# Feed-forward hidden tiles grouped 6, 5, 5, 6 in place of 6, 6, 5, 5

**Trace summary.** One profiled execution on the slowest core, in us unless ns is written; L12 is line 12 of the kernel. 1 busy time (PEld: TensorE's weight loads), 2 busy tenths in 40 slices (PEclk: granted clock), 3 DMA queues, 4 the chain that ended last, 5 costly groups with the idle time before them and its releaser, 6 DMA issues.

```text
span 2925.5 us, 46737 instructions
## 1 busy us (share of the span) xinstructions
PE 2794.1 (96%) x19569; PEld 2510.9 (86%) x19569; DVE 1881.1 (64%) x3089; ACT 1130.9 (39%) x1790; POOL 32.3 (1%) x32
## 2 busy tenths in 40 slices
PE   6999999999999999999989999999999999999996
PEld 6999998776757899999979999977766588999996
DVE  2675776445766656676666856774366766675677
ACT  3532333323455443333353423333235535432333
POOL 0000000000000000000000000001000000000000
PEclk9999999999999999999999999999999999999998
DMA  8232236103220223233523232351131212233231
GB/s 268 72 93 83 66 91 223 58 15 88 100 94 15 87 75 85 73 86 95 180 89 89 76 94 80 110 162 58 29 119 55 95 30 87 67 92 87 66 86 59
DMA packets 361989, 261.85 MB, mean 90 GB/s; under 512 B 29296, under 2 KB 312244, under 8 KB 361524
## 3 DMA queue, kind: packets, MB, share of 16 engines
q1 hardware_dynamic: 361780, 258.87, 29.1%
HBM read 255.26 MB, written 3.57 MB: 88 GB/s over the span
## 4 chain that ended last, share of the span: by engine, by line
PE 87%; DVE 7%; DMA 2%; ACT 2%; issue 1%; SPq 1%; DVEq 0%; ACTq 0%; PEldq 0%
PE banks L870 19%; PE banks L713 13%; PE banks L833 10%; PE banks L835 10%; PE banks L834 10%; PE banks L799 5%; PE banks L1372 4%; PE banks L1314 1%; PE banks L660 1%; DMA w_slots<-in_ffn_w_gu 1%; PE banks L967 1%; PE banks L1352 1%; PE banks L1335 1%; PE banks L1140 1%; DVE x_res L2212 1%
## 5 line engine op out<-in xcount | busy, mean ns | idle before, releaser
L1416 ACT ACTIVATE w_split<-w_slots 128x1024 fp32r<-128x1024 f32 (+3 forms) x296 | 273.0, 945 | 276.3 <-PE banks L870 216.2
L833 PE MATMUL banks<-t_hi,w_split 128*128 128x320 f32 x1152 | 356.0, 309 | 0.0
L835 PE MATMUL banks<-t_hi,w_split 128*128 128x320 f32 x1152 | 356.0, 309 | 0.0
L834 PE MATMUL banks<-t_lo,w_split 128*128 128x320 f32 x1152 | 356.0, 309 | 0.0
L870 PE MATMUL banks<-hid_hi,w_split 128*128 128x320 f32 x1408 | 327.6, 315 | 11.5 <-DVE x_res L2122 11.3
L713 PE MATMUL banks<-h_mod,w_slots 128*128 128x320 f32 (+1 forms) x1024 | 286.4, 439 | 1.4 <-DMA w_slots<-in_w_in 0.7
L833 PE MATMUL banks<-h_hi,w_split 128*128 128x320 f32 x864 | 267.1, 309 | 0.7 <-DVE ext L2187 0.7
L834 PE MATMUL banks<-h_lo,w_split 128*128 128x320 f32 x864 | 267.0, 309 | 0.0
L835 PE MATMUL banks<-h_hi,w_split 128*128 128x320 f32 x864 | 267.0, 309 | 0.0
L713 PEld LDWEIGHTS banks<-h_mod,w_slots 128*128 128x128 f32 (+1 forms) x1024 | 193.7, 191 | 84.4 <-issue 5.6
L870 PEld LDWEIGHTS banks<-hid_hi,w_split 128*128 128x128 f32 x1408 | 243.6, 192 | 12.9 <-DVE x_res L2122 12.8
(11 more groups left out here) (337 smaller groups left out, 5770.2 us busy)
## 6 DMA issues: line engine op xcount, KB each, us to landing
w_slots<-in_ffn_w_gu SPq DMA_DIRECT2D x176, 512.0 KB, 5.1
arena<-in_w_mod SPq DMA_DIRECT2D x26, 2048.0 KB, 9.3
w_slots<-in_ffn_w_down SPq DMA_DIRECT2D x192, 192.0 KB, 2.6
w_slots<-in_w_mod SPq DMA_DIRECT2D x8, 2048.0 KB, 8.7
w_slots<-in_w_in SPq DMA_DIRECT2D x6, 2048.0 KB, 8.1
w_slots<-in_ffn_w_down SPq DMA_DIRECT2D x64, 128.0 KB, 2.5
w_slots<-in_w_out SPq DMA_DIRECT2D x4, 2048.0 KB, 8.7
w_slots<-in_w_in SPq DMA_DIRECT2D x6, 1024.0 KB, 6.1
```

What stands on the lines that cost most here:

```text
L833: mm(out, WQL[:, w, j], xhi[:, j], start=fresh and j == 0, stop=False, skip_group_check=True)
L834: mm(out, WQH[:, w, j], xlo[:, j], start=False, stop=False, skip_group_check=True)
L835: ins = mm(out, WQH[:, w, j], xhi[:, j], start=False, stop=j == PAIRS - 1, skip_group_check=True)
L1416: return nc.scalar.activation(out, in_, func, **kw)
```

**Old kernel.**

| what | value |
|---|---|
| time, median of 3 | 2930.05 us (2929.97 to 2930.3) |
| profiled execution, its time | 2927.29 us |
| profiled execution, its span | 2925.5 us |
| TensorE matmul busy | 2794.1 us (96%) |
| VectorE busy | 1881.1 us (64%) |
| ScalarE busy | 1130.9 us (39%) |
| DMA mean | 90 GB/s |
| mean granted TensorE clock | 0.986 of full |

**Task.**

```python
def swiglu(h, w_gu, w_down):
    gate, up = jnp.split(h @ w_gu, 2, axis=-1)
    return (jax.nn.silu(gate) * up) @ w_down

# in trunk_layer, for each of the two feed-forward blocks
x = layer_norm(ALPHA * x + 0.5 * gate * swiglu(modulate(x, shift, scale), w_gu, w_down), ln_g, ln_b)
```

**Modification.** The middle of the list of group sizes: the second group has five tiles instead of six, the fourth and last has six instead of five. There are still 22 tiles, 32 down jobs and the same matmuls in each block. The last group's down jobs begin at the same index in the list of jobs, 46 of 54.

```diff
-GROUPS, FG, PLAIN = (6, 6, 5, 5), 6, 4
+GROUPS, FG, PLAIN = (6, 5, 5, 6), 6, 4
```

**Outcome.** Run time stayed within half a per cent, down by 0.40%.

| | before | after |
|---|---|---|
| time, median | 2930.07 us (5 runs, 2929.97 to 2931.09) | 2918.15 us (5 runs, 2916.56 to 2918.91) |
| ratio | 1 | 0.9960, 95% interval 0.9948 to 0.9972 |
| profiled execution, time and span | 2927.29 and 2925.5 us | 2918.91 and 2917.1 us |
| TensorE matmul busy | 2794.1 us | 2795.0 us |
| mean granted clock | 0.986 | 0.985 |

The kernel is 11.9 us faster by the medians, 8.4 us by this pair of traces. The forecast was 2922.2 us with a range down to 2918.5 us: the direction is as forecast, the gain is larger and the time lies just under the range.

The account below looks back on a forecast made before the run. TensorE was taken to bound the feed-forward blocks except at their ends. Four blocks at 1.76 us plus about 0.9 us for the clock gave 8 us less, likeliest 2922.2 us, range 2918.5 to 2926.

Parts of the forecast that it names:

- The main cause: VectorE's fixed stretch after m = 4 idles TensorE up to 6.0 us; larger jobs inside it gain 1.76 us per block.
- The block that ends on a weight load: The block at 1448 ends on a load triggered at m = 5; gain about 1.76 us, two jobs' growth.
- Between m = 0 and m = 4 and in the second group I expect no new wait: There VectorE's work for a short job was taken to be well under 4.40 us, so no wait is added.
- The clock term: At m = 7 in three blocks: clock up gains up to 2 us, down costs up to 1.76; 0.3 us each taken.
- the forecast's danger: Low clock at another moment in block ends, over more matmuls: 3 us each in three blocks, 2931 to 2937 us.

**Why the gain was forecast too small.**

**The main cause, as forecast.** After output tile m = 4 of the last group VectorE centres four pairs of tiles and adds squares before it takes up the next down result. This takes 12.8 to 13.9 us from one residual add to the next, in every trace with the full centring, with any group sizes. TensorE has two down jobs in hand and then waits. With six tiles in the last group those jobs last 5.28 in place of 4.40 us, and 1.76 us of matmul work moves into each wait. TensorE's waits at the ends of the four blocks fell by 1.75 us each: the longest from 6.0 to 4.2 us, and in the other three blocks, where the wait is in two pieces, the first piece from 2.7 to 1.0 us twice and from 2.1 to 0.3 us. Times four blocks this is 7.04 us of the 11.9 us measured. Two runs show that it is this. Shortening the second group alone, with a last group still of five, left the time as it was (2930.09 against 2929.27 us). And with the centring cut to a few columns, so that VectorE's stretch was 4.6 us shorter, the change of order was worth 2.6 in place of 11.9 us.

**The block that ends on a weight load: right.** For the second feed-forward block, whose end waits for weights of the next stage and not for the last down job, the forecast was about 1.76 us. Each order was traced twice, and the two pairs of traces gave 1.71 and 1.96 us.

**"Between m = 0 and m = 4 and in the second group I expect no new wait": true, but an old wait went away.** In the second group nothing was lost: from a block's first residual add to that of m = 0 in the last group it is 6.16 us less in every block of both pairs of traces, which is 7.04 less the 0.88 us by which m = 0 grew. The old wait lay between m = 0 and m = 4: the residual adds were 20.76 us apart in the first block of before, where the second block, with the same work there, has 19.75. The chain of waits of the kernel before has its cause: weights of 128 KB that took 6.61 us to land beside two loads of 2 MB (median over the kernel 2.5 us), and VectorE splits them ahead of the residual add:

```profile
455.35 6.61 DMA w_slots<-in_ffn_w_down
...
461.98 0.85 ACT w_split L1416
...
462.92 0.96 DVE w_split L1972
463.88 1.06 DVE x_res L2122 x3
```

Jobs of 5.28 us hide this: the adds are 23.26 us apart in all three blocks with such loads, in both traces. They grew by 12.64 us over four blocks where 14.08 was forecast, so 1.4 us were gained in the first pair of traces, and 0.3 us in the second. It is a delay that differs from execution to execution. The last group cut to four tiles shows the same from the other side: the delays grew and the kernel became 15.9 us slower, not 7.

**The clock term, mis-sized; this is the step that failed.** The forecast knew two cases: the clock stays up, and a block gains up to 2 us more, or it falls as before, and the last job m = 7 grows by up to 1.76 us. It allowed 0.3 us a block, 0.9 in all. Neither case came. The clock fell in every block of both traces of the new order, but it was back sooner, and over the three blocks the 36 matmuls of m = 7 lost less to it than the 30 before. Against the full rate (29 starts of 0.1467 us and a last matmul of 0.309 us, 4.56 us; 5.44 us for 36) the last jobs of the three blocks lost 1.65, 2.77 and 2.15 us before and 1.65, 1.55 and 1.66 us after: 1.7 us gained. In the second pair, with 7.06, 7.41 and 6.78 us before and 7.07, 6.85 and 7.09 us after, it is 2.9 us. The last block shows it; the granted clock is the third number from the end. First the kernel before, whose m = 7 begins at 2891.71, then the kernel after, whose m = 7 begins at 2882.95:

```profile
2889.40:2896.20 6.80, 4.49 (x17) 4.49 (x18) 6.37 (x12) 1.50 (x3) 0.00 (x0) 0.50 0.01 2
2896.30:2898.40 2.10, 2.10 (x15) 1.84 (x13) 0.19 (x1) 0.00 (x0) 0.00 (x0) 1.00 0.00 0
```

```profile
2883.30:2886.60 3.30, 3.30 (x14) 3.30 (x13) 3.08 (x6) 1.04 (x2) 0.00 (x0) 0.50 0.02 5
2886.70:2890.10 3.40, 3.33 (x23) 3.06 (x21) 0.99 (x2) 0.02 (x1) 0.00 (x0) 1.00 0.00 0
```

The lower level lasted 6.8 us before and 3.4 us after. Over all traces with the full centring and a last group of five, in the three blocks that end on m = 7 and without the one whose wait was filled, it lasted 6.8 us in nine cases of eleven and 3.4 us in two; with a last group of six it was 3.4 us in six of six. With the wait of the last block filled by 26 small matmuls of constants, in the old order, the clock stayed at 1.00 and the 30 matmuls of m = 7 took 4.7 us in place of 6.7, which shows that the idle wait is what lowers it. That the wait's length sets how long the lower level lasts is argued from the counts and not shown by a run of its own. The Trainium skill, page "TensorE: Matmul & The Clock Gate", part 1 on the HAM clock gate, names the two levels, 1.2 and 2.4 GHz, says that activity releases the lower one, and that how many matmuls run at it varies from run to run; the traces agree (the same 30 matmuls of the first block took 6.21 us in one trace and 7.06 us in the other).

**The sum.** The four blocks, new order less old, in us, by VectorE's residual adds and the start of the mean's copy:

| stretch | forecast | first pair of traces | second pair |
|---|---|---|---|
| block's start to its first residual add | 0 | +1.0 | -0.2 |
| to the add of m = 0 of the last group | -24.6 | -24.6 | -24.6 |
| to the add of m = 4 | +14.1 | +12.6 | +13.8 |
| to the mean's copy | +2.6 | +1.9 | +0.5 |
| sum | -7.9 | -9.1 | -10.6 |

The last row of stretches is the term that was mis-sized: 3.5 us of growth of m = 7 less 0.9 us for the clock were forecast. The 1.0 us lost at the blocks' starts in the first pair, where the code is untouched, is 0.7 us in the third block. The lower clock at the end of the block before it lasted past the mean's copy, 1.4 us in the kernel before (from 1471.47 us on) and 3.1 us in the kernel after (from 1467.02 us on), and TensorE was busy all that time:

```profile
1471.50:1472.80 1.30, 1.30 (x3) 0.55 (x3) 1.26 (x3) 0.40 (x1) 0.00 (x0) 0.50 0.02 6
```

```profile
1467.10:1470.10 3.00, 3.00 (x25) 1.68 (x27) 2.93 (x5) 2.02 (x2) 0.00 (x0) 0.50 0.01 3
```

In the second pair it was 1.6 and 3.4 us, and that start was 1.15 us longer. This is the forecast's danger, the low clock at another moment, in a small size; that the order causes it is not shown.

What is left up to the medians' 11.9 us (13.6 in another set of runs), some 3 us, has no stage assigned: the mixers differ by +0.75 and -1.1 us in the two pairs, and single executions of the old order spread from 2925.5 to 2932.5 us. The first trace of before was of a quick execution, 2.8 us under its median, and that of after of one 0.8 us over its own, so that pair shows 8.4 us where the medians show 11.9. Where a median execution of the old order spends those microseconds stays open.

**The range.** Its lower end, 2918.5 us, was 0.35 us too high. It held the mechanism's size and some of the clock, but no term for waits that the change might remove elsewhere in the last group. The traced blocks' gains, 9.1 and 10.6 us, would have lain inside it; the part with no stage assigned carried the median just past its end.

**What to carry to other kernels.**

When one engine has a stretch of fixed length at the end of a stage and another runs out of queued work in it, put the largest pieces of that work there and the small ones where nothing waits. The total need not change, and here each 0.88 us of the two jobs queued inside the wait was paid back in full. Add up all the waits in that place, under whatever name they stand: in three of four blocks most of the fall stood under another line than the down jobs' own. Look at the same time at small delays that long pieces hide, late loads above all, by laying out the spacing of one repeated instruction and comparing it with what its work should take. An idle wait costs more than its length, since the clock behind it is low for a few microseconds: here 1.4 to 2.9 us on the next job, with idle time of 2.5 to 6.0 us ahead of it.

**What the runs showed of the hardware that was not expected.**

- Twenty-six small matmuls of constants in an idle wait of 6 us kept the granted clock at 1.00. The next 30 matmuls took 4.7 in place of 6.7 us. But the clock then fell behind the next wait, of 2.3 us, and the mean product took 4.1 in place of 2.4 us, so only 1.1 of the 2 us were kept.
- A mixer stage whose code was the same in every kernel took 489.7 to 494.2 us from execution to execution, more than a block gains here.
- Beside two 2 MB loads a 128 KB load took 6.6 us to land in one kernel and a 64 KB load 9.0 us in another, against 2.5 us in the median of either kind. The DMA engines moved 367 and 342 GB/s meanwhile.
